# Two-layer trunk with a mixture of experts: weight halves 4 to 7 held on another event, norm loads in another turn of the experts, and a table load of ScalarE in the router

## The chip, the cores and the metric

The kernel runs on one core of a Trainium2 chip. The metric is the device time of one execution in microseconds; lower is better. TensorE multiplies, ScalarE (ACT) and VectorE (DVE) copy out of PSUM and split operands, GpSimd (POOL) issues gathers and scatters, and SyncE (SP) issues the weight loads.

## What is computed

A trunk of two layers over 512 rows of 1024 float32 numbers. Layer 0 mixes with chunked gated linear attention, layer 1 with a forgetting attention of 16 heads; behind each mixer stands a layer norm, then a grouped mixture of 16 experts, then another layer norm. The change lies around the experts:

```python
def grouped_moe(x, router_w, router_bias, w_gate, w_up, w_down):
    scores = softmax(xt @ router_w)
    ...                       # best group of 4, its top 2 experts, gates
    h = silu(einsum('td,edf->tef', xt, w_gate)) * einsum('td,edf->tef', xt, w_up)
    h = h * gates[..., None]
    y = einsum('tef,efd->td', h, w_down)
    return y

h = layer_norm(ALPHA * h + mix, ln_g[layer, 0], ln_b[layer, 0])
ffn = grouped_moe(h, router_w, router_bias, moe_w_gate[layer], moe_w_up[layer], moe_w_down[layer])
h = layer_norm(ALPHA * h + ffn, ln_g[layer, 1], ln_b[layer, 1])
```

Each expert has gate and up weights of 1024 x 512 and down weights of 512 x 1024, 6.3 MB in float32; the 32 experts of both layers make 201 MB.

## The kernel before, in words

**Precision.** Every product runs as three float32r matmuls of 128x512: high by high, high by low, low by high (`products`, lines 715 to 717). So each weight is split: ScalarE casts it to a high part (`high_half`, line 1335), VectorE subtracts that for the low part (`low_half`, line 1592).

**Halves.** Within the experts, weights come in halves of 1 MB (`HALVES = 96` per layer, issued on SyncE at line 500 in the function `experts` of SyncE). The order is gate 0, up 0, gate 1, up 1, down 0, gate 2, up 2, down 1 and so on, two halves each. Eight halves fit at a time (`RAW_HALVES = 8`). Halves 0 and 1 are issued while the mixer's output projection runs, 2 and 3 when `w_free` tells that the projection has freed its buffers, 4 to 7 right behind the wait of line 493, and half n from 8 on when TensorE has used half n - 8 (`half_used`).

**Entry of the experts.** VectorE writes the normed rows tile by tile (four tiles of 128 rows), and GpSimd stores each to `h_rows` in DRAM (line 591); the first two count on `first_rows_stored`, the last two on `last_rows_stored`. Meanwhile the router picks experts. The first gather (line 605, function `gather`) reads the rows of expert 0 out of `h_rows` once their numbers are known; TensorE turns them (line 877), ScalarE and VectorE split them (lines 1345 and 1806), and the first gate matmul starts. TensorE runs `idle_products` (line 795) in the waits of the router, so that its clock stays up.

**Turns.** In turn e TensorE multiplies gate e, turns the gathered rows of e + 1 (line 877), multiplies up e, then down e - 1, and turns the hidden tile of e (line 886), which VectorE has made (line 1835) out of ScalarE's silu (line 1370) and the up result. GpSimd in its turn e scatters the result of e - 1 into `sum_rows`, adding (line 611), for e from 1 to 14, and then gathers the rows of e + 3, for e up to 12. It issues the two norm loads (line 599, scale and shift of the next layer norm, each one row of 1024 broadcast to 128 partitions, 512 KB) in turn 1, between that turn's scatter and its gather (line 633). A scatter waits until ScalarE has copied the result out of PSUM (line 1388). All of GpSimd's transfers go through one queue, SyncE's through another, ScalarE's through a third.

**ScalarE's tables.** The exponential of the router (line 1319) and the silu (line 1370) live in different tables. The load of the silu's table is placed by the compiler ahead of the first activation that needs it, which is line 1370 in turn 0. Behind the exponential, the router part of ScalarE fills `info`, scales the last tile of the residual (line 1291) and copies the sums of picks (line 1325).

Of the kernel before, what the change touches and what calls it, by code (L numbers as in the profile page):

```python
# [11 lines left out]
ACT = mybir.ActivationFunctionType  # L12
# [31 lines left out]
def yoco_trunk(nc, x, gla_w_in, gla_w_gk, gla_b_gk, gla_norm_g, gla_w_out, kv_w, forget_bias, fox_w_qg,  # L44
# [52 lines left out]
    RAW_HALVES, HIGH_HALVES = 8, 6  # L97
    RAW_SLOTS = [(1, 0, 2, 3), (0, 1, 2, 3)]
    COLD_SLOTS = (3, 4, 5)
    turns = []  # L100
    for e_ in range(E + 1):
        if e_ < E:
# [12 lines left out]
    def half_count(L, n):  # L115

        return L * HALVES + n + 1

    def mix_piece(n):

        L, p = (0, n) if n < fox0 else (1, n - fox0)
        return L, p, 2 * p % PAIRED, (2 * p + 1) % PAIRED

    def released_for(n, high):

        L, p, lo_slot, hi_slot = mix_piece(n)
        if p >= (1 if high else 3):
            return before_mix[L] + p - (1 if high else 2)
        return 0

    ctx = ExitStack()
    with ctx:
        def sb(name, shape, dt=F32):
            return ctx.enter_context(nc.sbuf_tensor(name, shape, dt))

        def sem(name):
            return ctx.enter_context(nc.semaphore(name))
# [38 lines left out]
        ln_r = sb("ln_r", [P, T, 3])  # L176
        half = sb("half", [P, T * H_A])
# [116 lines left out]
        first_rows_stored, last_rows_stored = sem("first_rows_stored"), sem("last_rows_stored")  # L294
# [7 lines left out]
        gathered = [sem("gathered0"), sem("gathered1")]  # L302
# [124 lines left out]
        def dealt(v, m):  # L427
            return v.rearrange("p (q m) -> p m q", m=m)
# [4 lines left out]
        def half_slot(L, n):  # L433

            return RAW_SLOTS[L][(n % RAW_HALVES) // 2], slice((n % 2) * HALF, (n % 2 + 1) * HALF)
# [11 lines left out]
        @block.sync  # L447
        def _(sp):
            for t in range(T):
                sp.dma_start(H[:, t, :], x[0, t * P:(t + 1) * P, :]).then_inc(x_loaded[t], 16)  # L450

            def load(slot, src):
                dst = ring[:, slot, :].rearrange("p (k n) -> p k n", k=src.shape[1])
                sp.dma_start(dst, src).then_inc(w_loaded[slot], 16)

            def cols(w, c):
                return w[:, c * BANK:(c + 1) * BANK].rearrange("(k p) n -> p k n", p=P)

            def straight(n0, srcs):
                for m, src in enumerate(srcs):  # L460
                    n = n0 + m
                    if n == fox0 + 1:
                        load_sums(0)
                    if n in (fox0, fox0 + 1):
                        held = [m for m in range(HALVES) if half_slot(0, m)[0] == mix_piece(n)[2]]
                        sp.wait_ge(half_used, half_count(0, held[-1]))
                    if released_for(n, False):
                        sp.wait_ge(w_free, released_for(n, False))
                    load(mix_piece(n)[2], src)
                    if n == 3:  # L470
                        sp.dma_start(shift_w, router_w.rearrange("(q k) n -> q k n", q=P)).then_inc(shift_loaded, 16)
                        for L in range(DEPTH):
                            sp.dma_start(shift_col[:, L, :], ln_b[L, 0:1, :].rearrange("a (q k) -> q (a k)", q=P)
                                         ).then_inc(shift_loaded, 16)

            def load_sums(L):

                sp.wait_ge(cold_end, L + 1)
                for done in scattered:
                    sp.wait_ge(done, 16 * (SCATTERED // 2) * (L + 1))  # L480
                for t in range(T):
                    sp.dma_start(H[:, t, :], sum_rows[t * P:(t + 1) * P, :]).then_inc(sums_loaded[t], 16)

            def experts(L):
                for n in range(HALVES):
                    kind, e = turns[n // 2]
                    h = n % 2
                    if n < 2:
                        sp.wait_ge(w_free, before_moe[L] - 2)
                    elif n < RAW_HALVES:  # L490
                        sp.wait_ge(w_free, before_moe[L])
                        if n == 4:
                            sp.wait_ge(gathered[0], 16 * (8 * L + 1))
                    else:
                        sp.wait_ge(half_used, half_count(L, n - RAW_HALVES))
                    slot, c = half_slot(L, n)
                    w = {"gate": moe_w_gate, "up": moe_w_up, "down": moe_w_down}[kind]
                    src = w[L, e].rearrange("(q k) f -> q k f", q=P)
                    ks = src.shape[1] // 2
                    sp.dma_start(ring[:, slot, c].rearrange("p (k f) -> p k f", k=ks),  # L500
                                 src[:, h * ks:(h + 1) * ks, :]).then_inc(half_loaded[n % RAW_HALVES], 16)

            w_in, w_out, w_qg, w_o2 = gla_w_in[0], gla_w_out[0], fox_w_qg[0], fox_w_out[0]
            straight(gla0, [cols(w_in, c) for c in range(6)] + [cols(w_out, c) for c in range(2)])
            experts(0)
            straight(fox0, [cols(kv_w, 2), cols(kv_w, 3), cols(kv_w, 0), cols(w_qg, 0), cols(w_qg, 2),
                            cols(kv_w, 1), cols(w_qg, 1), cols(w_qg, 3), cols(w_o2, 0), cols(w_o2, 1)])
            experts(1)
            load_sums(1)
            for t in range(T - 1):  # L510
                sp.wait_ge(ln_ready, 3 * T + t + 1)
                sp.dma_start(out[0][t * P:(t + 1) * P, :], H[:, t, :]).then_inc(stored, 16)
            for p in range(2):
                c = slice(p * BANK, (p + 1) * BANK)
                sp.wait_ge(ln_ready, 4 * T + p)
                sp.dma_start(out[0][(T - 1) * P:T * P, c], H[:, T - 1, c]).then_inc(stored, 16)
            sp.wait_ge(stored, 16 * (T + 1))
# [3 lines left out]
        def _(pool):  # L521
            own = Steps(pool_step)
# [92 lines left out]
            def experts(L):  # L615
# [9 lines left out]
                for e in range(E + 1):  # L625
                    if 1 <= e <= SCATTERED:
                        pool.wait_ge(y_ev, 2 * (E * L + e))
                        if e == 1:
                            pool.wait_ge(sums_begun, 16 * T * (L + 1))
                        else:  # L630
                            pool.wait_ge(scattered[e % 2], 16 * (SCATTERED // 2 * L + (e - 2) // 2 + 1))
                        scatter(yb[:, (e - 1) % 2, :], tokv[:, (e - 1) % TABLES, 1:2], scattered[(e - 1) % 2])
                    if e == 1:
                        load_ln(2 * L + 1)
                    if e + 3 < E:
                        pool.wait_ge(tbl_ev, 2 * (E * L + e + 4))
                        pool.wait_ge(xt_done, 2 * (E * L + e + 2))
                        gather(xg[:, (e + 3) % 2, :], tokv[:, (e + 3) % TABLES, 0:1], gathered[(e + 3) % 2])
# [61 lines left out]
        def _(pe):  # L700
# [153 lines left out]
            def experts(L):  # L854
# [105 lines left out]
                with pe.If(most > P):  # L960
# [3 lines left out]
                    with pe.Fori(0, E) as e:  # L964
                        n_rows = pe.value_load(counts[0:1, bass.ds(e, 1)], min_val=0, max_val=S)
                        with pe.If(n_rows > P):
                            before = pe.value_load(parts[0:1, bass.ds(e, 1)], min_val=0, max_val=6 * E + 1)
                            w_gate, w_up, w_down = (
                                ring[:, slot, :].rearrange("p (k n) -> p k n", k=k)
                                for slot, k in zip(COLD_SLOTS, (K, K, KE)))  # L970
                            with pe.Fori(0, 3) as m:
# [239 lines left out]
        def _(act):  # L1211
            own = Steps(act_step)
# [76 lines left out]
            def scale_residual(L, t):  # L1289
                act.wait_ge(ln_ready, 2 * L * T + t + 1)  # L1290
                act.mul(dealt(H[:, t, :], K), blocks(Hp[:, t, :], K), ALPHA).then_inc(h_scaled, 1)
# [25 lines left out]
            def router(L):  # L1317
                act.wait_ge(rt_in, L + 1)
                act.activation(rt[1], rt[0], ACT.Exp).then_inc(rt_exp, 1)
                for m in range(2):  # L1320
                    act.copy(info[:, :, 0:E, m], row_id[:, :].unsqueeze(2).to_broadcast([P, T, E])
                             ).then_inc(rt_info, 1)
                scale_residual(L, T - 1)
                act.wait_ge(rt_ranks, L + 1)
                act.copy(total[:, :], ps[0:1, 5, 0:E]).then_inc(rt_total, 1)

# [10 lines left out]
            def experts(L):  # L1337
# [59 lines left out]
                with act.If(most > P):  # L1397
                    with act.Fori(0, E) as e:
                        n_rows = act.value_load(counts[0:1, bass.ds(e, 1)], min_val=0, max_val=S)
                        with act.If(n_rows > P):  # L1400
                            before = act.value_load(parts[0:1, bass.ds(e, 1)], min_val=0, max_val=6 * E + 1)
                            for slot, w in zip(COLD_SLOTS, (moe_w_gate, moe_w_up, moe_w_down)):
                                src = w[L][bass.ds(e, 1), :, :].rearrange("e (q k) f -> q (e k) f", q=P)
# [800 lines left out]
```

## Time and profile before

| what | value |
|---|---|
| median of three runs | 1248.89 us (1242.84 to 1249.43) |
| the profiled execution, as timed | 1247.82 us |
| its span in the trace | 1246.0 us |
| TensorE busy | 1202.1 us, 96% of the span |
| VectorE, ScalarE busy | 888.3 us (71%), 702.2 us (56%) |
| expert stage, layer 0 | about 262 to 580 us of the span |
| expert stage, layer 1 | about 905 to 1226 us of the span |
| bytes moved, mean rate | 281.54 MB, 226 GB/s |
| mean granted clock of TensorE | 0.986 |

How to read it: busy shares are means over stages with different limits. A row of the timeline is one group of like instructions on one engine, with the idle time of the engine ahead of it in brackets and what ended that. The chain follows the work that ended last back to what released it; a piece that begins with DMA there is a transfer that something waited for, from its issue to its landing. Granted clock 1.00 means 2.4 GHz, 0.50 means 1.2 GHz.

### The profile page before, as it was taken

What the parts mean: (1) busy time and instruction counts of PE and PEld (TensorE: products, weight loads), DVE (VectorE), ACT (ScalarE), POOL (GpSimd) and SP (SyncE); (2) the same over time, 40 slices, a digit from 0 to 9 for tenths busy, and PEclk for the clock granted to TensorE, in tenths of its full rate; (3) what the DMA queues carried; (4) which work ended last, traced back from release to release, by engine and by line L of the source; (5) the groups of instructions that cost most, each with busy time, mean ns of one, the idle gap of its engine ahead of it and who ended that gap; (6) DMA issues with size and microseconds to landing.
All of it is one profiled execution on the core that took longest, in us unless ns stands there. A gap on an engine that the chain in (4) does not pass through costs nothing.

```text
span 1246.0 us, 15037 instructions
## 1 busy us (share of the span) xinstructions
PE 1202.1 (96%) x5830; PEld 954.9 (77%) x5831; DVE 888.3 (71%) x1153; ACT 702.2 (56%) x872; POOL 183.0 (15%) x158
## 2 busy tenths in 40 slices
PE   7999999999999999999999999999989999999995
PEld 5787588877788888786887766678868888887873
DVE  5234655669899989989433455675569898998986
ACT  4423524247777776874333554564257677777682
POOL 1000010210222221211000000000212132122111
PEclk9999999999999999999899999999999999999998
DMA  8232031159999999987211420322269999999973
GB/s 282 70 103 100 1 102 68 51 190 419 379 372 370 371 379 366 353 336 278 68 69 51 152 85 18 114 90 85 101 237 388 393 357 379 378 360 372 363 261 125
DMA packets 66348, 281.54 MB, mean 226 GB/s; under 512 B 12855, under 2 KB 13111, under 8 KB 41699
## 3 DMA queue, kind: packets, MB, share of 16 engines
q1 hardware_dynamic: 49248, 247.55, 51.9%
q0 software_dynamic: 12288, 28.42, 7.9%
q10 hardware_dynamic: 4738, 4.57, 1.1%
q8 instruction: 48, 0.79, 0.3%
q14 instruction: 26, 0.20, 0.0%
HBM read 270.99 MB, written 25.20 MB: 238 GB/s over the span
## 4 chain that ended last, share of the span: by engine, by line
PE 71%; DMA 12%; DVE 10%; ACT 3%; issue 2%; POOL 1%; DVEq 0%; SPq 0%; POOLq 0%; ACTq 0%
PE ps L715 19%; PE ps L717 18%; PE ps L716 18%; DMA ring<-in_moe_w_up_dram 8%; DVE ring_r L1592 4%; DMA arena<-h_rows,tokv 4%; PE ps L1158 2%; PE ps L1168 2%; PE ps L1181 1%; PE ps L877 1%; PE ps L886 1%; ACT ring_r L1335 1%; DVE xgT_r L1806 1%; DVE arena L1835 1%; PE ps L764 1%
## 5 line engine op out<-in xcount | busy, mean ns | idle before, releaser
L1592 DVE TENSOR_TENSOR ring_r<-ring,ring_r 128x2048 fp32r<-128x2048 f32 x128 | 292.4, 2288 | 21.6 <-ACT ring_r L1335 21.5
L1335 ACT CAST ring_r<-ring 128x2048 fp32r<-128x2048 f32 x128 | 242.9, 1925 | 38.3 <-DMA ring<-in_moe_w_gate_dram 28.3
L716 PE MATMUL ps<-ring_r,xgT_r 128*128 128x512 f32 x528 | 206.8, 392 | 0.0
L1335 ACT CAST high_r<-ring 128x2048 fp32r<-128x2048 f32 x64 | 121.9, 1911 | 109.6 <-DMA ring<-in_moe_w_up_dram 109.6
L1592 DVE TENSOR_TENSOR ring_r<-ring,high_r 128x2048 fp32r<-128x2048 f32 x64 | 146.3, 2292 | 36.9 <-ACT high_r L1335 36.4
L611 POOL DMA_INDIRECT sum_rows<-arena,tokv x28 | 57.4, 2051 | 397.9 <-ACT arena L1388 397.9
L716 PEld LDWEIGHTS ps<-ring_r,xgT_r 128*128 128x128 f32 x528 | 100.0, 189 | 18.8
L715 PE MATMUL ps<-ring_r,xgT_r 128*128 128x512 f32 x272 | 109.6, 403 | 0.0
L717 PE MATMUL ps<-ring_r,xgT_r 128*128 128x512 f32 x272 | 106.7, 392 | 0.0
L1586 DVE TENSOR_TENSOR ring_r<-ring,ring_r 128x1024 fp32r<-128x1024 f32 x72 | 84.3, 1222 | 31.3 <-ACT ring_r L1249 31.3
L715 PE MATMUL ps<-high_r,xgT_r 128*128 128x512 f32 x256 | 102.8, 401 | 1.3 <-DVE xgT_r L1806 1.3
L715 PE MATMUL ps<-featT,ring_r 128*128 128x512 f32 x256 | 103.8, 405 | 0.0
L715 PE MATMUL ps<-ring_r,featT 128*128 128x512 f32 x256 | 102.2, 399 | 0.0
L717 PE MATMUL ps<-ring_r 128*128 128x512 f32 x256 | 100.2, 392 | 0.0
L716 PE MATMUL ps<-ring_r,featT 128*128 128x512 f32 x256 | 100.2, 391 | 0.0
L717 PE MATMUL ps<-high_r,xgT_r 128*128 128x512 f32 x256 | 100.1, 391 | 0.0
L717 PE MATMUL ps<-featT,ring_r 128*128 128x512 f32 x256 | 100.1, 391 | 0.0
L716 PE MATMUL ps<-ring_r 128*128 128x512 f32 x256 | 99.8, 390 | 0.0
L715 PE MATMUL ps<-ring_r,hidT_r 128*128 128x512 f32 x240 | 93.6, 390 | 0.0
L717 PE MATMUL ps<-ring_r,hidT_r 128*128 128x512 f32 x240 | 93.5, 390 | 0.0
L716 PE MATMUL ps<-ring_r,hidT_r 128*128 128x512 f32 x240 | 93.4, 389 | 0.0
L605 POOL DMA_INDIRECT arena<-h_rows,tokv x32 | 70.1, 2192 | 73.4 <-DVE tokg L1800 40.5
(275 smaller groups left out, 2128.9 us busy)
## 6 DMA issues: line engine op xcount, KB each, us to landing
ring<-in_moe_w_gate_dram SPq DMA_DIRECT2D x64, 1024.0 KB, 13.4
ring<-in_moe_w_up_dram SPq DMA_DIRECT2D x64, 1024.0 KB, 14.7
ring<-in_moe_w_down_dram SPq DMA_DIRECT2D x64, 1024.0 KB, 14.1
ring<-in_gla_w_in_dram SPq DMA_DIRECT2D x6, 2048.0 KB, 10.0
ring<-in_kv_w_dram SPq DMA_DIRECT2D x4, 2048.0 KB, 11.9
ring<-in_fox_w_qg_dram SPq DMA_DIRECT2D x4, 2048.0 KB, 8.3
ring<-in_gla_w_out_dram SPq DMA_DIRECT2D x2, 2048.0 KB, 7.9
h_rows<-arena POOLq DMA_DIRECT2D x8, 512.0 KB, 2.9
```

Source lines behind the costliest of these rows:

```text
L605: pool.indirect_dma_start(out=dst, out_offset=None, in_=h_rows, in_offset=bass.IndirectOffsetOnAxis(ap=rows, axis=0), bounds_check=last_ro ...
L611: pool.indirect_dma_start(out=sum_rows, out_offset=bass.IndirectOffsetOnAxis(ap=rows, axis=0), in_=src, in_offset=None, bounds_check=last_ ...
L715: pe.matmul(o, left[0], right[0], start=k == 0, stop=False)
L716: pe.matmul(o, left[0], right[1], start=False, stop=False)
L717: return pe.matmul(o, left[1], right[0], start=False, stop=k == n_k - 1)
L764: mm = pe.matmul(ps[:, 6, t * n:(t + 1) * n], part, w[:, k, :, :].rearrange("p a n -> p (a n)"), start=k == 0 and m == 0, stop=k == K - 1 ...
L877: mm = pe.transpose(ps[:, kk, j * P:(j + 1) * P], src[:, (4 * kk + j) * P:(4 * kk + j + 1) * P], ident[:, :])
L1158: pe.matmul(ps[:, SCORE + a, 0:(i + 1) * P], kq[rows, p % 3, 1, i * P:(i + 1) * P], kq[rows, p % 3, 0, 0:(i + 1) * P], start=True, stop=Tr ...
L1168: mm = pe.transpose(ps[:, TURNED + a, n * P:(n + 1) * P], prob[:, s % 3, a, n * P:(n + 1) * P], ident[:, :])
L1335: act.copy(high, w).then_inc(half_high, 1)
L1586: dve.tensor_tensor(low, w, high.bitcast(F32), ALU.subtract).then_inc(w_low, 1)
L1592: dve.tensor_tensor(low, w, high.bitcast(F32), ALU.subtract).then_inc(half_low, 1)
```

## The change

It does three things, in both layers. SyncE's halves 4 to 7 wait for the landing of the last two stores of normed rows, where they waited for the landing of the first gather. GpSimd issues the norm loads in its turn 12, where it issued them in turn 1. ScalarE runs a silu on one column, into a column of `ln_r` that nothing reads, in the router behind the scaling of the last tile, so that the table is loaded there.

```diff
+    LN_TURN = 12
...
                     elif n < RAW_HALVES:
                         sp.wait_ge(w_free, before_moe[L])
                         if n == 4:
-                            sp.wait_ge(gathered[0], 16 * (8 * L + 1))
+                            sp.wait_ge(last_rows_stored, 32 * (L + 1))
...
                         scatter(yb[:, (e - 1) % 2, :], tokv[:, (e - 1) % TABLES, 1:2], scattered[(e - 1) % 2])
-                    if e == 1:
+                    if e == LN_TURN:
                         load_ln(2 * L + 1)
                     if e + 3 < E:
...
                 scale_residual(L, T - 1)
+                own.mark(act.activation(ln_r[:, 0, 2:3], half[:, 0:1], ACT.Silu))
                 act.wait_ge(rt_ranks, L + 1)
                 act.copy(total[:, :], ps[0:1, 5, 0:E]).then_inc(rt_total, 1)
```

## Rows read from the trace of the kernel before

**Rows 1.** windows: PE, PEld, DVE, ACT, POOL busy, PEclk, DMA share, GB/s

```profile
350.00:500.00 150.00, 149.40 (x727) 124.39 (x725) 137.81 (x119) 112.43 (x97) 37.28 (x16) 1.00 1.00 371
...
262.99:272.00 9.01, 8.06 (x58) 6.24 (x57) 6.71 (x20) 3.87 (x3) 2.14 (x2) 1.00 0.16 46
...
906.20:916.90 10.70, 10.00 (x68) 7.84 (x66) 8.09 (x28) 5.62 (x4) 2.13 (x2) 1.00 0.15 38
```

**Rows 2.** the chain that ended last, in order of time: start us, us, what

```profile
267.49 4.49 DMA arena<-h_rows,tokv
...
314.57 18.49 DMA arena<-h_rows,tokv
...
407.43 0.87 PE ps L877 x8
425.56 0.87 PE ps L877 x8
...
912.54 4.30 DMA arena<-h_rows,tokv
...
1055.06 0.87 PE ps L877 x8
```

**Rows 3.** timeline, TensorE, tiles 4, 15, 15: start us, us, what [idle <-releaser]

```profile
333.11 1.12 PE L877 MATMUL ps<-ident,arena 128*128 128x128 f32 x4 [2.23 <-DMA arena<-h_rows,tokv]
...
536.57 1.03 PE L877 MATMUL ps<-ident,arena 128*128 128x128 f32 x8
...
1184.20 1.03 PE L877 MATMUL ps<-ident,arena 128*128 128x128 f32 x8
```

**Rows 4.** timeline of TensorE, first hidden tile turned, in either layer

```profile
288.04 0.66 PE L886 MATMUL ps<-ident,arena 128*128 128x128 f32 x4 [1.29 <-DVE arena L1835]
...
935.26 1.12 PE L886 MATMUL ps<-ident,arena 128*128 128x128 f32 x4 [3.64 <-DVE arena L1835]
```

**Rows 5.** windows where the granted clock is about half; columns as in group 1

```profile
332.90:336.40 3.50, 3.29 (x12) 3.00 (x13) 2.97 (x3) 3.02 (x4) 2.18 (x1) 0.51 1.04 398
...
933.70:940.50 6.80, 5.24 (x17) 4.47 (x18) 6.80 (x8) 5.35 (x4) 0.00 (x0) 0.50 1.02 427
```

**Rows 6.** timeline of GpSimd, last store of normed rows, first layer

```profile
258.91 0.58 POOL L591 DMA_DIRECT2D h_rows<-arena  x1 [2.60 <-DVE arena L1673]
```

**Rows 7.** line 591, its store at 258.9, time from issue to landing

```profile
DMA to landing us min/median/max: 4.1/4.1/4.1
```

**Rows 8.** timeline of SyncE, halves 4 and 5 issued, either layer

```profile
272.05 0.90 SPq L500 DMA_DIRECT2D ring<-in_moe_w_gate_dram  x2
...
916.90 0.88 SPq L500 DMA_DIRECT2D ring<-in_moe_w_gate_dram  x2
```

**Rows 9.** the page, DMA issues: all stores of normed rows, KB, median us

```profile
h_rows<-arena POOLq DMA_DIRECT2D x8, 512.0 KB, 2.9
```

**Rows 10.** line 605, the gather at 273.9 (third tile, first layer)

```profile
DMA to landing us min/median/max: 9.0/9.0/9.0
```

**Rows 11.** timeline of VectorE, the low part of half 5, second layer

```profile
930.07 2.29 DVE L1592 TENSOR_TENSOR ring_r<-ring,ring_r 128x2048 fp32r<-128x2048 f32 x1 [1.55 <-ACT ring_r L1335]
```

**Rows 12.** timeline of GpSimd, scatter and gather around turns 1 and 12

```profile
311.07 1.99 POOL L611 DMA_INDIRECT sum_rows<-arena,tokv  x1 [14.89 <-ACT arena L1388]
...
519.91 1.98 POOL L611 DMA_INDIRECT sum_rows<-arena,tokv  x1 [13.84 <-ACT arena L1388]
522.23 2.50 POOL L605 DMA_INDIRECT arena<-h_rows,tokv  x1 [0.34 <-issue]
...
1167.55 1.99 POOL L611 DMA_INDIRECT sum_rows<-arena,tokv  x1 [13.87 <-ACT arena L1388]
```

**Rows 13.** ring, the half issued at 519.1 (turn 14's up weights)

```profile
DMA to landing us min/median/max: 15.9/15.9/15.9
```

**Rows 14.** timeline of ScalarE, first layer: tile 0 turned, table load

```profile
272.71 1.07 ACT L1345 CAST xgT_r<-ps 128x512 fp32r<-128x512 f32 x2 [4.15 <-PE ps L877]
...
283.62 1.28 ACT L1370 ACT_TABLE_LOAD   x1
```

## The prediction

> **What bounds the kernel now.** I read the busy shares first, then the windows of the expert stages, then the chain in order of time, and last the idle gaps of TensorE and what released each. In the middle of an expert stage TensorE is busy 149.4 of 150 us at the full clock while the DMA share is 1.00 at 371 GB/s [rows 1]: two resources are full at once, and TensorE is the tighter by a hair. A turn there takes 425.56 - 407.43 = 18.13 us [rows 2]. So a change can only win where TensorE is idle or at the lower clock, and can lose by making it idle anywhere. The reader should look for three kinds of place: the entry of each stage, where TensorE waits for the first gather (4.49 and 4.30 us on the chain [rows 2]); single idle gaps such as the 2.23 us before tile 4 [rows 3] and the 3.64 us before the first hidden tile of the second layer [rows 4]; and the half-clock stretches behind them [rows 5].
>
> **Part 1, halves 4 to 7 go earlier.** The last store of normed rows is issued at 258.91 and takes 4.1 us, so it lands at 263.0 [rows 6, 7]; the halves are issued at 272.05 [rows 8]. They move up by 9.0 us in the first layer and by 10.7 us in the second, into windows where the DMA share is 0.16 and 0.15 [rows 1]. w_free is already satisfied then, since halves 2 and 3 wait for the same count and lie before. On SyncE's queue only later halves stand behind this wait, and they wait for TensorE anyway.
>
> What it costs: the first gather is issued at 267.49, 4.5 us after the halves start (6.3 us in the second layer, 912.54 against 906.2), so it no longer has the DMA engines to itself. No trace shows the first gather beside weights. The lower bound is a store that met one half still under way: 4.1 us against the usual 2.9 [rows 7, 9], +1.2. The upper bound is the third gather, issued 1.8 us after the same four halves: 9.0 us [rows 10] against 4.5 for the first, +4.5. The latter is the same kind of transfer in the same company and so the nearer row; but more of the 4 MB is through when the first gather comes, so I take +4.0 and, in the second layer, +3.0. Nothing covers it: the gather, its transposes and the first matmul follow each other on the chain. TensorE's idle time before the transposes grows to some 4 to 5 us. For what such idle costs in clock I read the two windows at a granted clock of 0.5 (1.2 instead of 2.4 GHz): 3.29 us of work behind an idle of 2.23 us, hence 1.6 us lost, and 5.24 us of work around an idle of 3.64 us, hence 2.6 lost [rows 3, 4, 5]. I take 1.6 per entry (0 to 2.6). Sum of the entry: 4.0 + 3.0 + 3.2 = **+10.2 us** (2.4 to 14.2).
>
> The Trainium skill, page "DMA: Bandwidth & Descriptors", section "Queues, rings and completion order", says that a DMA engine takes turns between the queues that have work, a packet at a time. By that rule the gather keeps a share of every engine whatever SyncE has queued, it loses little over a us, and the sum would be that of the first rival, near 1251. The 4.1 us of the store fits that rule, the 9.0 us of the third gather does not.
>
> What it gives: in the second layer, half 5 lands so late that VectorE works on its low part from 930.07 to 932.36 after an idle of 1.55 us [rows 11], then builds a one-hot, the low part of tile 1 and the first hidden tile. TensorE waits 3.64 us for that; in the first layer, where the halves were in time, 1.29 us, which is the length of VectorE's product after the last matmul and stays [rows 4]. So 3.64 - 1.29 = 2.35 us go, with the 2.6 us of half clock behind: **-5.0 us** (-2.4 to -5.0).
>
> **Part 2, the norm loads leave turn 1.** They stand on GpSimd's queue between the scatter of tile 0 and the gather of tile 4. That scatter starts at 311.07 [rows 12] and the gather lands at 314.57 + 18.49 = 333.06 [rows 2], 22.0 us later. TensorE waits 2.23 us for it [rows 3]. Around turn 12 the same pair without loads between is quicker, the gather being issued 2.3 us after the scatter instead of 3.5. With the loads gone the wait goes, and 1.6 us of clock: **-3.8 us**. What is late next there is nothing of TensorE's: the gathers after it show no wait.
>
> **Part 3, the norm loads enter turn 12.** They now stand between the scatter of tile 11 (519.91) and the last gather, that of tile 15 (522.23) [rows 12]. TensorE turns tile 15 at 536.57 [rows 3], so the gather may land at most 16.7 us after the scatter. By the pair of turn 1 it lands 22.0 us after it, at 541.9: TensorE waits 5.3 us. In the second layer the scatter is at 1167.55 and the turning at 1184.20: 1189.5, again 5.3 us. The DMA share is as full as it was in turn 1, so the price carries over. The scatter waits for ScalarE's copies, and ScalarE waits for weights that take 15.9 us to land [rows 13]; with a lead of the weights the scatter may come earlier against TensorE, so I take 4.6 us (3.0 to 5.3). The idle is longer than the 3.64 us of [rows 4], so the clock costs 2.6 (1.6 to 2.6). Two layers: 2 x (4.6 + 2.6) = **+14.4 us** (9.2 to 15.8). Behind the gather on GpSimd's queue are only scatters, which wait for ScalarE; the norm that reads the loads comes only behind the last turn. If another order of queues hid this wait, part 3 would cost nothing.
>
> **Part 4, less backlog.** Six turns from 425.56 to 536.57 take 111.0 us instead of 6 x 18.13 = 108.8, seven from 1055.06 to 1184.20 take 129.1 instead of 126.9 [rows 2, 3]: 2.2 us per layer are lost to weights that land after 15.9 us [rows 13]. Four MB moved into idle DMA time and two 0.5 MB loads moved behind these turns should remove that: **-4.4 us** (0 to -4.4).
>
> **Part 5, the table.** The load of 1.28 us at 283.62 goes to the router [rows 14]. There ScalarE has 4.15 us of idle before it takes tile 0 [rows 14], which hides 1.28 us and a one-column activation; if that cover were gone, it would cost 1.3 us per layer. At its old place the first hidden tile waits for the last matmul, not for ScalarE. I count **0** (-0.6 to +0.3; the lower end if the earlier activation frees VectorE).
>
> **The sum.** 10.2 - 5.0 - 3.8 + 14.4 - 4.4 = +11.4 us. The profiled execution took 1247.82 us, 1.1 us under the median of the three runs shown; so 1259.2, and I say **1259**. Most of the loss is part 3, which only exists because turn 12 still has a gather to issue.
>
> **The rivals.** First, the entry gather is served fairly beside the weights: it costs 2 x 1.2 us and no clock, 7.8 less than my sum, **1251**. For it speaks the store [rows 7, 9], against it the third gather [rows 10].
>
> Second, on the other side: the lead of the weights makes the late gather come in time. The mechanism sits in turn 12: with 4 MB less outstanding, the copies, the scatter and all that follows it are earlier against TensorE, and the queue drains faster. It decides from the point where scatter to landing is under 16.7 us instead of 22.0. Then the 14.4 us of part 3 vanish: **1245**, not slower than before. Against it: the first turn's 22.0 us were taken on just such a young queue, with latencies not yet at their worst.
>
> Third, both of these together: **1237**, clearly faster.
>
> Fourth, all costs at their upper ends and no backlog gained: entry 14.2, late 15.8, part 4 zero: 1247.8 + 14.2 + 15.8 - 5.0 - 3.8 = **1269**.
>
> That the change does not do what it says can be left out for the hold, since the store lands well before the old release; for the table it would change nothing, as part 5 is zero either way.
>
> **How the numbers follow.** My forecast has a chance of 0.50, the first rival 0.17, the second 0.13, the third 0.10, the fourth 0.10. A measurement of this kernel tells about 0.5%, 6.2 us, from no change: that is under 1242.7 or over 1255.1 against the median. Slower: nearly all of the forecast's case (0.43) and the fourth, 0.53. Same: the first rival, the upper part of the second, and the lower tail of the forecast, 0.29. Faster: the third, and the rest of the second, 0.18. The range from 1241 to 1268 leaves out the third rival and the end of the fourth.
>
> **What would show it.** In the changed profile: halves 4 and 5 issued near 263 and 906, and the DMA share of the hold no longer 0.16. The first gather at 8 to 9 us in the chain, if part 1 is right, or under 6, if the first rival is. No idle of TensorE before tile 4, and about 1.3 us before the first hidden tile of both layers. A wait for the gather of tile 15 of 4 to 5 us in both layers with half clock behind it: without it, part 3 is wrong, and with it most of the sum. Turns of 18.1 us up to turn 12 show part 4. The table load beside the router with idle ScalarE time left after it shows part 5.

## The result, and the profile after

The changed kernel takes 1257.57 us (median of six runs, 1253.62 to 1259.83) against 1247.24 us for the kernel before (six runs beside it): ratio 1.0076, 95% interval [1.0056, 1.0096]. It is slower by 0.8%; the forecast was 1259. Between the medians lie 10.3 us. The span of the profiled execution grew by more, from 1246.0 to 1257.6 us.

First the page of the changed kernel: its head, the busy time, and two lines of the 40 slices.

```profile
span 1257.6 us, 15039 instructions
## 1 busy us (share of the span) xinstructions
PE 1205.4 (96%) x5830; PEld 959.6 (76%) x5831; DVE 887.5 (71%) x1153; ACT 702.2 (56%) x874; POOL 182.2 (14%) x158
...
PEclk9999999989999999989899999999989999999998
DMA  8232021179999999987212420322279999999972
```

The work is the same; the span is not. Now SyncE's timeline at the two entries and the windows of the old hold and of the middle stage (columns as in [rows 1]).

```profile
262.93 0.80 SPq L501 DMA_DIRECT2D ring<-in_moe_w_gate_dram  x2
263.78 1.15 SPq L501 DMA_DIRECT2D ring<-in_moe_w_up_dram  x2
283.36 3.05 SPq L501 DMA_DIRECT2D ring<-in_moe_w_down_dram  x2
...
914.54 0.80 SPq L501 DMA_DIRECT2D ring<-in_moe_w_gate_dram  x2
```

```profile
350.00:500.00 150.00, 150.00 (x727) 125.30 (x726) 137.99 (x119) 112.97 (x97) 37.48 (x16) 1.00 1.00 373
262.85:272.00 9.15, 8.18 (x59) 6.34 (x57) 6.81 (x21) 5.43 (x6) 2.15 (x2) 1.00 0.90 346
274.50:281.30 6.80, 5.25 (x17) 4.25 (x17) 3.31 (x3) 3.82 (x4) 0.99 (x1) 0.50 0.53 208
540.80:547.60 6.80, 5.86 (x18) 4.98 (x19) 5.62 (x4) 5.16 (x6) 0.06 (x1) 0.50 0.67 248
914.47:924.00 9.53, 8.87 (x62) 6.91 (x60) 7.00 (x23) 5.98 (x6) 2.14 (x2) 1.00 0.91 351
926.50:933.30 6.80, 4.59 (x15) 3.79 (x16) 2.66 (x3) 3.17 (x4) 0.99 (x1) 0.50 0.41 166
1192.70:1199.50 6.80, 4.77 (x16) 4.10 (x17) 4.79 (x4) 5.26 (x6) 1.16 (x1) 0.50 0.64 242
```

The halves start 9.1 us earlier and the DMA share of the hold rises from 0.16 to 0.90. But look at the next window: from 274.5 to 281.3 the share is 0.53, because half 8 waits for TensorE and is issued only at 283.36. Most of the idle DMA time was moved, not removed: from 262.85 to 320 the DMA share is 0.89, and it was 0.86 before. Four windows stand at a granted clock of 0.50; the middle of the stage is now busy for all of its 150 us.

Then the four gathers in the chain that ended last (start us, us, what), and TensorE's timeline where it waits.

```profile
267.43 8.59 DMA arena<-h_rows,tokv
...
523.17 18.53 DMA arena<-h_rows,tokv
...
919.68 8.98 DMA arena<-h_rows,tokv
...
1175.22 19.46 DMA arena<-h_rows,tokv
```

```profile
276.06 1.97 PE L878 MATMUL ps<-ident,arena 128*128 128x128 f32 x8 [4.93 <-DMA arena<-h_rows,tokv]
...
293.68 0.65 PE L887 MATMUL ps<-ident,arena 128*128 128x128 f32 x4 [1.27 <-DVE arena L1837]
...
541.75 1.54 PE L878 MATMUL ps<-ident,arena 128*128 128x128 f32 x6 [5.20 <-DMA arena<-h_rows,tokv]
...
928.71 1.54 PE L878 MATMUL ps<-ident,arena 128*128 128x128 f32 x6 [5.27 <-DMA arena<-h_rows,tokv]
...
946.01 0.66 PE L887 MATMUL ps<-ident,arena 128*128 128x128 f32 x4 [1.26 <-DVE arena L1837]
...
1194.73 1.54 PE L878 MATMUL ps<-ident,arena 128*128 128x128 f32 x6 [6.14 <-DMA arena<-h_rows,tokv]
```

The waits of [rows 3, 4], 2.23 and 3.64 us, are gone (1.26 us stay before the hidden tile). Waits of 4.93 to 6.14 us stand at four places instead. At the two entries TensorE had waited 0.84 and 0.60 us before, at tile 15 not at all. Last, ScalarE in the router of the first layer:

```profile
262.94 1.28 ACT L1325 ACT_TABLE_LOAD   x1
264.24 0.20 ACT L1325 ACTIVATE ln_r<-half 128x1 f32<-128x1 f32 x1
264.51 0.16 ACT L1327 COPY arena<-ps 1x16 f32<-1x16 f32 x1
```

The copy of the sums is at 264.51, as early as before; the table load is free there.

The span cut by tile transposes (their starts in the timeline of TensorE), us. The sums are TensorE's first matmul of line 842 (843 in the changed kernel), right behind the last down product.

| stretch | layer 0: before, after | layer 1: before, after |
|---|---|---|
| last store of normed rows to tile 0 | 13.1, 17.2 | 14.5, 17.6 |
| tile 0 to tile 1 | 8.2, 9.8 | 8.3, 9.5 |
| tile 1 to tile 2 | 14.2, 14.2 | 19.0, 14.2 |
| tile 2 to tile 14 | 224.4, 218.6 | 222.3, 218.3 |
| tile 14 to tile 15 | 17.7, 23.1 | 17.7, 24.0 |
| tile 15 to the sums of the last tiles | 35.4, 37.3 | 35.8, 36.9 |

Before rounding, the differences add up to +7.1 and +2.8 us. The stretch between the layers adds 1.7, the rest nothing; that is the 11.6 us by which the span grew.

### The profile page after: what moved, and what is told of

The parts are those of the page before. It is cut to its first block, busy times and chain, and to the rows that moved or that the text cites. A ratio compares the mean times of both kernels' runs of the same rounds, so it can differ in the third digit from the quotient of the medians.

```text
span 1257.6 us, 15039 instructions
## 1 busy us (share of the span) xinstructions
PE 1205.4 (96%) x5830; PEld 959.6 (76%) x5831; DVE 887.5 (71%) x1153; ACT 702.2 (56%) x874; POOL 182.2 (14%) x158
## 4 chain that ended last, share of the span: by engine, by line
PE 85%; DMA 7%; DVE 4%; issue 2%; ACT 1%; POOL 1%; DVEq 0%; SPq 0%; POOLq 0%; ACTq 0%
PE ps L716 23%; PE ps L718 22%; PE ps L717 22%; DMA arena<-h_rows,tokv 4%; DMA ring<-in_moe_w_up_dram 3%; PE ps L878 2%; PE ps L1159 2%; PE ps L1169 2%; PE ps L1182 1%; PE ps L887 1%; PE ps L765 1%; PE ps L821 1%; PE ps L1078 1%; PE ps L1083 1%; PE ps L863 1%
## 5 line engine op out<-in xcount | busy, mean ns | idle before, releaser
L1594 DVE TENSOR_TENSOR ring_r<-ring,ring_r 128x2048 fp32r<-128x2048 f32 x128 | 292.1, 2287 | 12.7 <-ACT ring_r L1337 12.5
L716 PE MATMUL ps<-high_r,xgT_r 128*128 128x512 f32 x256 | 105.0, 410 | 0.0
L718 PE MATMUL ps<-high_r,xgT_r 128*128 128x512 f32 x256 | 101.6, 397 | 0.0
## 6 DMA issues: line engine op xcount, KB each, us to landing
ring<-in_moe_w_gate_dram SPq DMA_DIRECT2D x64, 1024.0 KB, 10.3
ring<-in_kv_w_dram SPq DMA_DIRECT2D x4, 2048.0 KB, 11.6
```

The costliest lines, as they stand in the source:

```text
L716: pe.matmul(o, left[0], right[0], start=k == 0, stop=False)
L718: return pe.matmul(o, left[1], right[0], start=False, stop=k == n_k - 1)
L1594: dve.tensor_tensor(low, w, high.bitcast(F32), ALU.subtract).then_inc(half_low, 1)
```

## The experiments

Ratios are against the kernel before on the same chip, with the 95% interval.

**Each part alone.** The first keeps only the new hold:

```diff
-                            sp.wait_ge(gathered[0], 16 * (8 * L + 1))
+                            sp.wait_ge(last_rows_stored, 32 * (L + 1))
```

> Only the hold of halves 4 to 7 is changed (stores of normed rows instead of the first gather); norm loads in turn 1 and the table as before. My theory: the first gather takes about 8.8 us in both layers, which costs 8.8 us of idle and about 5 us of half clock; the wait for the first hidden tile of the second layer falls from 3.64 to 1.3 us (-5); the wait for the gather of tile 4 behind the norm loads stays at 2 us or more and now shows in both layers; the turns from 10 on take 18.2 instead of 18.4 to 19 us (-4), since the weights have a lead. Sum near +6: about 1253 us against 1247. Rival: the even turns come from the norm loads leaving turn 1, not from the hold: then turns 10 to 13 still take 18.6 to 19 us here, and the time is about 1258.

Measured: 1249.11 us, ratio 1.0019 [1.0004, 1.0033]. Its chain has the first gathers of both layers and, in the second, that of tile 4:

```profile
267.77 8.66 DMA arena<-h_rows,tokv
...
911.77 9.47 DMA arena<-h_rows,tokv
...
962.19 19.08 DMA arena<-h_rows,tokv
```

The late first gather is there in both layers, without the other parts. The late turns stay at 18.3 to 19.8 us (layer 0: 18.4, 18.7, 18.7, 19.8), as the rival said. But the time did not follow it: the wait before tile 4 vanished in the first layer and was 0.39 us in the second. In the first layer the scatter ahead of that gather now starts 4.2 us before TensorE turns tile 3, against 1.5 us in the kernel before. The late entry is not needed for that: the last run below has no late entry, the same 4.2 us, and no wait there either, so the lead of the weights is the likelier cause. The hold alone costs about 2 us net, where I expected 6.

The second moves only the norm loads.

```diff
-                    if e == 1:
+                    if e == 12:
```

> Only the norm loads move, from turn 1 to turn 12; hold and table as before. My theory: the wait of 2.2 us before tile 4 goes with its half clock (-3.8); TensorE waits 5 to 6 us for the gather of tile 15 in both layers, with 6.8 us of half clock behind each (+11 and +5); the late turns stay at 18.6 to 19 us. Sum near +12: about 1259 us. Rival one: the late wait needs the lead of the weights or the delayed entry and is small here: about 1246. Rival two: the loads leaving turn 1 alone make the late turns even (18.2 us): about 1255.

Measured: 1253.56 us, ratio 1.0058 [1.0039, 1.0078]. TensorE's timeline:

```profile
540.26 1.12 PE L878 MATMUL ps<-ident,arena 128*128 128x128 f32 x4 [5.62 <-DMA arena<-h_rows,tokv]
...
1188.88 1.33 PE L878 MATMUL ps<-ident,arena 128*128 128x128 f32 x5 [6.54 <-DMA arena<-h_rows,tokv]
```

The late wait needs neither the lead of the weights nor the late entry, so the first rival falls. The second rival fits in one layer only: turns 10 to 12 of layer 1 became even (18.1 to 18.3 us), those of layer 0 did not (18.5 to 18.7). Of the 12 us that I had expected, 6.3 came. What made the rest good is seen in part only, in those even turns; this profile also has no half clock ahead of the first gather of the second layer, where that of the kernel before has 3.4 us.

The third adds only the one-column silu.

```diff
                 scale_residual(L, T - 1)
+                own.mark(act.activation(ln_r[:, 0, 2:3], half[:, 0:1], ACT.Silu))
```

> Only the one-column silu in the router is added. My theory: the table load lies in idle time of ScalarE at its new place and at its old one the hidden tile waited for other things: within 0.5 us of before in the first layer; in the second layer at most 1 us sooner. Time 1246 to 1248, not told from before. Rival: the load at line 1370 sat on the path of the first hidden tile: 1.3 us per layer, about 1244.5, and the 3.64 us idle of the second layer falls to 2.4.

Measured: 1247.0 us, ratio 1.0002 [0.9986, 1.0018]. The table is worth nothing that can be measured. The idle before the hidden tile of the second layer was 3.02 us instead of 3.64, but it was 3.04 us in the run before this one, which has no table load in the router; so that is not the table's doing. The three ratios of the single parts, 1.0019, 1.0058 and 1.0002, add up to 1.0079, where all three together gave 1.0076.

**Turn 12: queue order or full engines?** One turn later, behind the last gather:

```diff
-    LN_TURN = 12
+    LN_TURN = 13
```

> The changed kernel with the norm loads in turn 13 instead of 12, so behind the last gather. My theory: the late wait is made by two loads ahead of the gather in GpSimd's queue; here the gather of tile 15 lands about 14.5 us after its scatter, TensorE does not wait (5.2 + 6.1 us go) and the half clock behind it goes (5 us): 1257.6 - 16 = about 1241.5 us, faster than the kernel before. Rival: the gather is late because the scatter is late or the DMA engines are full: the idle of 5 to 6 us stays and the time is 1257; half way between, 1249, if the loads behind the gather slow the weights of the last turns by what they took in turn 12.

Measured: 1246.93 us, ratio 0.9994 [0.998, 1.0008]. From 1257.57 that is 10.6 us less, not 16. The waits for tile 15 are gone (17.7 us from tile 14 to 15 in both layers). What did not come back is the end: from tile 15 to the sums it took 37.3 and 37.7 us, against 35.4 and 35.8 before, with no half clock in it. In the first layer TensorE stands three times for some 0.4 us, twice on VectorE's low parts and once on a hidden tile:

```profile
558.34 0.50 PE L716 MATMUL ps<-high_r,xgT_r 128*128 128x512 f32 x1 [0.39 <-DVE ring_r L1594]
561.80 0.47 PE L716 MATMUL ps<-ring_r,hidT_r 128*128 128x512 f32 x1 [0.42 <-DVE ring_r L1594]
565.20 0.66 PE L887 MATMUL ps<-ident,arena 128*128 128x128 f32 x4 [0.41 <-DVE arena L1837]
```

ScalarE, which feeds VectorE there, waits 2.99 and 1.86 us for the last two up halves, against 2.45 and 0.55 us in the kernel before. So loads in the last turns slow the last weights, and the end takes 1.9 us more per layer. In the changed kernel TensorE has no idle time behind tile 15; there the half clock had taken about as much.

The same transfers in turn 12, with only their order exchanged:

```diff
-                    if e == LN_TURN:
-                        load_ln(2 * L + 1)
                     if e + 3 < E:
...
                         gather(xg[:, (e + 3) % 2, :], tokv[:, (e + 3) % TABLES, 0:1], gathered[(e + 3) % 2])
+                    if e == LN_TURN:
+                        load_ln(2 * L + 1)
```

> The changed kernel, with one exchange in GpSimd's turn 12: the last gather is issued first, the two norm loads right behind it. The same transfers are under way within the same few us; only their order in GpSimd's queue differs. My theory (queue order): the gather of tile 15 lands 12 to 14 us after its issue, TensorE does not wait for it, and the time falls to that of the loads in turn 13, about 1247 us; the last turns still lose some 2 us per layer to slower weights. Rival (the DMA engines are full in turn 12 whatever the order): the gather still takes 16 us or more, TensorE still waits 3 us or more, about 1254 us.

Measured: 1247.82 us, ratio 0.9998 [0.9986, 1.0009]. GpSimd's timeline, and the gather's time to landing:

```profile
521.56 2.50 POOL L606 DMA_INDIRECT arena<-h_rows,tokv  x1 [0.33 <-issue]
524.07 0.62 POOL L600 DMA_DIRECT2D arena<-in_ln_g_dram  x1
524.63 0.63 POOL L600 DMA_DIRECT2D arena<-in_ln_b_dram  x1
```

```profile
DMA to landing us min/median/max: 12.2/12.2/12.2
```

12.2 us against 18.53, and 12.7 against 19.46 in the second layer, with the same loads under way. It is the order in GpSimd's queue, shown by exchanging nothing else.

One load ahead of the gather, the other a turn later:

```diff
-                    if e == LN_TURN:
-                        load_ln(2 * L + 1)
+                    if e in (12, 13):
+                        load_ln_part(2 * L + 1, (12, 13).index(e))
```

> The changed kernel with one norm load in turn 12 and the other in turn 13, so that only one stands ahead of the last gather. My theory (each load ahead of it holds the gather by its own time in the queue): the gather of tile 15 lands 3 to 4 us sooner than 18.5 and 19.5 us, TensorE waits 1.5 to 2.5 us instead of 5.2 and 6.1, and the half clock is 3.4 us or none. Time about 1250 us. Rival (the wait is all or nothing, by the turn in which the loads stand): 5 us of wait stay, 1257 us.

Measured: 1248.59 us, ratio 1.0015 [1.0, 1.003], and the waits

```profile
538.79 1.51 PE L883 MATMUL ps<-ident,arena 128*128 128x128 f32 x6 [1.86 <-DMA arena<-h_rows,tokv]
...
1184.99 1.09 PE L883 MATMUL ps<-ident,arena 128*128 128x128 f32 x8 [2.58 <-DMA arena<-h_rows,tokv]
```

In the first layer the last gather takes 12.2, 15.9 and 18.5 us to landing with no, one and two loads ahead of it, and TensorE waits none, 1.86 and 5.20 us: each load has its price.

**What the half clock costs.** Matmuls whose results are unused fill the waits of the changed kernel:

```diff
+                idle_products(18, 4)
                 pe.wait_ge(gathered[0], 16 * (8 * L + 1))
...
+                        if e + 1 == E - 1:
+                            for _ in range(18):
+                                pe.matmul(ps[:, 0, :], xgT[:, e % 2, 0, 0:P], xgT[:, e % 2, 0, 0:BANK], start=True, stop=True)
                         pe.wait_ge(gathered[(e + 1) % 2], 16 * (8 * L + (e + 1) // 2 + 1))
```

> The changed kernel with 18 extra matmuls of 128x512 (about 4.2 us at full clock, their results unused) in front of the wait for the first gather and of the wait for the gather of tile 15, in both layers; nothing else. It prices the half clock apart from the idle time. My theory: the matmuls fit into the idle of 4.9 to 6.1 us, the granted clock stays at 1.0 at these four places, and 2 to 2.6 us come back at each: 1257.6 - 9 = about 1248.5 us. Rival: the half clock costs little because the work behind the waits is limited by other engines: 1256.

Measured: 1249.85 us, ratio 1.0014 [0.9999, 1.0029], 7.7 us less than the changed kernel, though the gathers are no earlier. At tile 15 of the first layer the clock stays up:

```profile
544.00:551.00 7.00, 6.21 (x32) 5.29 (x33) 5.87 (x5) 5.17 (x5) 0.00 (x0) 1.00 0.73 251
```

At tile 15 of the second, 2.21 us of idle were left and 3.4 us of half clock came. So the half clock behind the four waits is worth some 8 us, about 2 us each, as an addition to the waits themselves. That rests on the medians, whose intervals leave some 3 us either way. The profile can't confirm it at the entries: it is of the slowest of the twelve runs, and a half-clock stretch of 10.2 us lies in its first router, where the first gather was issued 13.1 us behind the last store.

**Where the norm loads belong, and what the hold is worth.** The loads right behind the last store of normed rows, with the old hold:

```diff
                     if t == 2:
                         clear_pads(N // 2)
+                load_ln(N + 1)
```

> The old hold (first gather), the table in the router, and the norm loads issued on GpSimd right behind the last store of normed rows, in the stretch where the DMA share was 0.15. My theory: the loads land before the first gather is issued, so that gather stays at 4.3 to 4.5 us; no wait before tile 4, none before tile 15, last turns as before (35.4 and 35.8 us from the transposes of tile 15 to the sums, against 37.3 in the two kernels with loads in turns 12 and 13). From the last store to the transposes of tile 14 some 257.5 and 258.5 us: 2 and 3 to 5 us less than before. About 1241 us, faster than before by 0.4 to 0.5%. Rival: the loads delay the first gather or the halves behind it, and the gain is gone: 1247.

Measured: 1244.71 us, ratio 0.9959 [0.9936, 0.9982], but in two groups: five runs from 1237.56 to 1240.26, seven from 1243.73 to 1248.37. The profiled one is of the second group. In its timeline the first gather lands 4.27 us after its issue, unharmed, but it is issued late, at 272.64, 13.2 us behind the store instead of 8.6. TensorE's timeline says why, with the window beside it:

```profile
259.00 3.43 PE L820 MATMUL ps<-rw,turned 128*128 128x16 f32 x16
262.26 7.07 PE L795 MATMUL ps<-high_r 128*128 128x512 f32 x20
269.17 0.18 PE L831 MATMUL ps<-picked_b,upto_b 128*128 128x16 bf16 x1
```

```profile
256.80:267.00 10.20, 10.20 (x37) 9.04 (x36) 5.89 (x18) 5.95 (x8) 2.28 (x5) 0.50 0.77 296
```

The router's 20 idle matmuls, which take 4.8 us at the full clock, fell on a half-clock stretch, took 7.07 us, and held the ranks. The loads do no harm here.

With the new hold instead:

```diff
-                            sp.wait_ge(gathered[0], 16 * (8 * L + 1))
+                            sp.wait_ge(last_rows_stored, 32 * (L + 1))
...
+                load_ln(N + 1)
```

> As the run before, but with the new hold: halves 4 to 7 behind the stores of normed rows. It prices the hold alone with clean turns on both sides. My theory: the first gather takes 9 us instead of 4.4 and half clock follows it; what the lead gives back (first hidden tile of the second layer, even late turns) is nearly the same size, so the stretch from the last store to tile 14 is 259.7 us in both layers against 257.5 and 258.5, and the time is 2 to 4 us over the run before: 1244. Rival: the lead outweighs the gather, and this is the fastest of all: 1239.

Measured: 1245.18 us, ratio 0.9975 [0.9966, 0.9985]. The first gather takes 9.0 and 9.1 us, TensorE waits 5.33 and 5.69 us for it, and all turns from 2 to 12 take 18.1 to 18.2 us. The two medians don't differ; against the faster group of the run before it is 5 to 8 us slower, but that group is picked out by its time.

Old hold, loads at the entry, and ten idle matmuls instead of 20 at the head of TensorE's `router`:

```diff
-                idle_products(20, 4)
+                idle_products(10, 4)
```

> Norm loads at the entry and the old hold as two runs before, and 10 instead of 20 idle matmuls at the head of the router's part on TensorE (their results are unused). In several profiles a half-clock stretch falls on those 20 matmuls; they then take twice as long, the ranks come late, and the first gather is issued 10.2 or 13.2 us behind the last store instead of 8.6. My theory: this is what splits the twelve runs of the kernel with loads at the entry (1237.6 to 1240.3 and 1243.7 to 1248.4). With 10 matmuls even half clock leaves the router its time: first gather 8.6 to 9 us behind the store in both layers, runs in one group near 1239 to 1241. Rival: fewer idle matmuls bring the half clock down on the matmuls of the first experts more often; the gather is early but the time stays at 1244 to 1246.

Measured: 1244.61 us, ratio 0.9986 [0.997, 1.0002]. My theory fell. TensorE stood idle for 2.38 us in the router of both layers, half clock followed for 13.7 us each time, and the twelve runs spread from 1238.78 to 1248.84. The first gather was 9.2 and 10.0 us behind the store. That the half clock in the router splits the runs is argued from the profiles; a remedy was not found.

Half the dose: halves 4 and 5 behind the stores, 6 and 7 behind the first gather, loads at the entry:

```diff
                         if n == 4:
                             sp.wait_ge(last_rows_stored, 32 * (L + 1))
+                        if n == 6:
+                            sp.wait_ge(gathered[0], 16 * (8 * L + 1))
```

> Norm loads at the entry, table in the router; halves 4 and 5 behind the stores of normed rows, 6 and 7 behind the first gather. A half dose of the change's first part. My theory: the first gather waits for what is under way when it is issued. Four halves give 8.6 to 9.1 us, none 4.3 to 4.5; two halves with 1 to 1.5 MB left at its issue give 5.5 to 7. TensorE's idle before the first transposes is 2 to 3 us. Time 1241 to 1244. Rival (the queues share fairly, the price does not depend on how much is queued): still 8.6 us or more.

Measured: 1237.17 us (1236.03 to 1238.87), ratio 0.9916 [0.9901, 0.9932]. The first gathers in the chain:

```profile
269.64 4.46 DMA arena<-h_rows,tokv
```

```profile
908.99 6.56 DMA arena<-h_rows,tokv
```

It is faster than I expected, and faster than both kernels. The even turns stay (18.1 to 18.2 us from turn 2 to 12) though the first gather is short in one layer and 2.3 us longer than [rows 2] in the other. In the first layer it was issued 10.2 us behind the last store, some 7 us after the two halves; in the second 8.9 us behind the store and 5.7 us after them.

Is it the half dose or the place of the loads? The kernel before with the half dose alone (the same two waits for halves 4 and 6), norm loads in turn 1, no table:

> The kernel before with one thing changed: halves 4 and 5 behind the stores of normed rows, 6 and 7 behind the first gather as before; norm loads in turn 1, no table in the router. It asks whether half of the hold is a gain by itself or only with the norm loads at the entry. My theory: the first gather takes 4.3 to 6.5 us, the first hidden tile of the second layer waits 1.3 us, turns 4 to 13 get part of a lead, but the wait of some 2 us before tile 4 stays in both layers and the late turns lengthen again to 18.4 to 18.8: from the last store to tile 14 some 259 us in both layers, time 1242 to 1244. Rival: the lead is all that counts, the loads of turn 1 do no harm with it: 1238 as in the run with both.

Measured: 1240.03 us (1238.01 to 1243.18) where the kernel before took 1251.24 us on that chip: ratio 0.9911 [0.9884, 0.9938]. The chain:

```profile
267.64 4.59 DMA arena<-h_rows,tokv
...
909.88 4.49 DMA arena<-h_rows,tokv
```

My theory missed the time: I gave it 3 to 5 us, it brings 11. Turns 10 to 12 did lengthen as I said (18.5 to 18.8 us), but the wait before tile 4 was none in the first layer and 0.85 us in the second. Half of the hold alone gives as much as with the loads at the entry; a difference between the two can't be told. The profile accounts for 7.6 us of span, and 6.3 of them lie in one place: from the last store to tile 2 of the second layer it takes 35.5 us instead of 41.8. There the wait for the first hidden tile fell from 3.64 to 1.28 us, the half clock around it went, and the gather was issued 1.7 us sooner behind the store, which is the luck of the router's clock. Where the rest of the 11 us lies, no run shows.

## Why the prediction was right, and which steps missed

**Part 1, the entry gather.** In the forecast its price was the third gather's row; measured 8.59 and 8.98 us, +4.1 and +4.7 against [rows 2]. The +4.0 was right, the +3.0 of the second layer was not: the discount for the weights already through has no support. Half clock of 6.8 us followed in both; the stretch from tile 0 to 1 grew by 1.6 and 1.3 us, where 1.6 was taken. In the stretches of the table the second layer's entry grew by only 3.0 us, because the kernel before had its own half clock there, in the router (first gather 10.2 us behind the store). So 10.0 us against my 10.2, partly by luck.

By the rule of the Trainium skill, page "DMA: Bandwidth & Descriptors", section "Queues, rings and completion order", engines take turns between queues packet by packet. I had read it as a small loss; 4.1 to 4.7 us beside four halves speak against that reading, and 4.59 and 4.49 us beside two halves issued 4.4 and 4.7 us sooner fit a price that grows with what is left under way. How it grows is not shown: at the 6.56 us of the other run with two halves, a norm load ahead in the gather's own queue landed only 0.4 us after the gather's issue. The first rival is out.

**The first hidden tile.** -4.8 us in the table, -5.0 forecast.

**Part 2, turn 1.** The wait before tile 4 and its half clock went. From tile 2 to 14 the first layer lost 5.8 us: some 4.0 here, where the forecast has 3.8, and 2.0 in the late turns, less 0.2 given back between. By the hold alone the wait goes as well, so in the changed kernel it had two remedies, and the forecast named one.

**Part 3, turn 12.** The mechanism stands, by the exchange of order and by the dose. The two scatters of tile 11 in GpSimd's timeline:

```profile
519.67 1.99 POOL L612 DMA_INDIRECT sum_rows<-arena,tokv  x1 [13.79 <-ACT arena L1390]
```

```profile
1171.70 1.99 POOL L612 DMA_INDIRECT sum_rows<-arena,tokv  x1 [13.80 <-ACT arena L1390]
```

From scatter to landing it took 541.70 - 519.67 = 22.0 us in the first layer, the price of turn 1 [rows 2, 12] to the tenth, and 23.0 in the second. I had taken 4.6 us per wait since the scatter might come earlier against TensorE. It did so in turn 1 of the run with the hold alone, but not here: it starts 1.0 us behind the transposes of tile 14, as before, and TensorE waited 5.20 and 6.14. In the table the waits are +5.4 and +6.3 and the stretches behind them +1.9 and +1.0: 14.6 us against 14.4. That this comes so close is partly luck. The stretches from tile 14 to 15 grew by 11.7 us where 9.2 were forecast; behind them, waits of 0.72 and 0.83 us before the next hidden tile went, which the forecast did not count, and the half clock cost about 4.5 us where it has 5.2. One sentence of this part failed: that with the wait hidden it would cost nothing. Loads in turns 12 or 13 behind the gather still cost some 2 us per layer at the end.

**Part 4, the backlog.** -4.4 us forecast; the late turns gave 2.0 us in the first layer and 2.2 in the second. Another 1.9 us of the second layer came out of turns that the forecast left alone: the wait of 0.47 us before tile 4, and a turn of 19.3 us between tiles 5 and 6 that now takes 18.1. The single parts show that it needs both: with the hold alone the late turns stay long, with the loads moved alone those of the first layer do, and with the loads at the entry and the old hold those of both.

**Part 5, the table.** 0, and 1.0002 measured.

**The sum** was +11.4 us. The places where the change works give 10.0 - 4.8 - 4.0 + 14.6 - 4.2 - 1.9 + 0.2 = +9.9 us, and the medians differ by 10.3. That the span grew by 11.6, so near the forecast, is luck: 1.7 us of it lie in the mixer between the experts, where no part of the change works.

## What to carry to other kernels

A transfer behind which TensorE waits must have nothing ahead of it in its own queue and little beside it: here two weight halves fitted into an idle DMA stretch 4.4 and 4.7 us before a gather for nothing, while four cost it 4 to 5 us and some 2 us of clock. Put prefetches in by dose, and price a load moved out of one turn by the gather that stands behind it in the new one. Of the versions tried, half of the hold is the one to keep (ratios 0.992 and 0.991).

## What the runs showed of the hardware that I had not expected

Half-clock stretches come where no change was made, and their length differs from profile to profile. Between the layers it was 6.8, 10.2 or 13.7 us, and the time from the end of the first experts (the first transposes of the second layer's mixer) to the last store of the second layer's normed rows followed it: 319.0, 320.6 and 322.3 us, to the tenth, in all fourteen profiles. Here are the kernel before and the changed kernel:

```profile
612.80:623.00 10.20, 10.20 (x43) 9.67 (x43) 0.65 (x3) 1.68 (x3) 0.00 (x0) 0.50 0.45 170
```

```profile
619.30:633.00 13.70, 13.70 (x55) 12.64 (x55) 0.87 (x4) 4.00 (x6) 0.00 (x0) 0.50 0.36 138
```

And idle matmuls that are meant to keep the clock up become the path themselves once the clock is down: in the router the first gather moved from 8.6 to 10.2 us behind the store with 3.4 us of half clock, and to 13.2 us with 10.2 us of it. That the half clock does this through the 20 idle matmuls is read from the profiles; with ten of them the stretches were no shorter.
